# Value products three score steps behind their scores, in a fused pooling and attention layer

**Trace summary.** How to read it: one execution, slowest core, us unless ns; L and a number is a source line. 1 busy time by engine, 2 the same in 40 slices (tenths; PEclk the granted TensorE clock), 3 DMA queues, 4 the chain that set the end, 5 groups by cost and what they waited for, 6 DMA issues and landing times.

```text
span 346.5 us, 8275 instructions; the slowest of 8 cores (340.9 to 346.5 us)
## 1 busy us (share of the span) xinstructions
PE 326.6 (94%) x2512; PEld 208.5 (60%) x2512; DVE 219.8 (63%) x471; ACT 212.8 (61%) x440; POOL 66.8 (19%) x129
## 2 busy tenths in 40 slices
PE   5998689999999989999999999999999999999990
PEld 2345336877567656765677656856677556866650
DVE  1447615987888699749873888355672665165635
ACT  2588616887355854587549746667557547665624
POOL 5556302313043220022002200003000000000001
PEclk9999969999999999999999999999999999999996
DMA  7999997498505623603053002400033002300113
GB/s 142 205 183 209 197 222 121 105 199 235 165 2 174 177 67 118 216 13 124 3 175 114 1 3 85 160 2 3 0 124 121 2 3 71 112 3 0 55 69 121
DMA packets 11051, 35.53 MB, mean 103 GB/s; under 512 B 1377, under 2 KB 1905, under 8 KB 11010
## 3 DMA queue, kind: packets, MB, share of 16 engines
q1 hardware_dynamic: 8418, 27.41, 23.6%
q0 software_dynamic: 2448, 7.08, 14.1%
q10 hardware_dynamic: 144, 0.52, 0.4%
HBM read 33.70 MB, written 8.39 MB: 121 GB/s over the span
## 4 chain that ended last, share of the span: by engine, by line
PE 86%; DMA 5%; ACT 2%; issue 2%; DVE 2%; POOL 1%; DVEq 0%; ACTq 0%; POOLq 0%
PE bank L594 17%; PE bank L504 16%; PE bank L536 14%; PE bank L486 9%; PE bank L614 8%; PE bank L428 6%; DMA wag<-w_ag 4%; PE bank L457 2%; PE bank L468 2%; PE bank L416 2%; PE bank L400 2%; PE bank L559 1%; PE bank L479 1%; PE bank L622 1%; PE bank L514 1%
## 5 line engine op out<-in xcount | busy, mean ns | idle before, releaser
L727 ACT ACTIVATE pTb<-bank 128x512 bf16<-128x512 f32 x128 | 74.8, 598 | 42.2 <-PE bank L594 37.7
L594 PE MATMUL bank<-qr,keys 128*128 128x512 bf16 (+1 forms) x160 | 54.6, 357 | 0.0
L594 PE MATMUL bank<-qa,keys 128*128 128x512 bf16 (+1 forms) x160 | 54.5, 357 | 0.0
L614 PEld LDWEIGHTS bank<-Vaug,pTb 128*128 128x128 bf16 x512 | 38.1, 98 | 21.9 <-issue 1.8
L614 PE MATMUL bank<-Vaug,pTb 128*128 128x129 bf16 x512 | 48.4, 220 | 0.4 <-ACT pTd L737 0.2
L1005 POOL TENSOR_SCALAR stat<-stat 128x1 f32<-128x1 f32 (+1 forms) x31 | 10.2, 329 | 196.4 <-DVE junk L983 140.3
L486 PE MATMUL bank<-wag,xnT 128*128 128x512 bf16 x128 | 32.8, 403 | 3.8 <-DMA wag<-w_ag 3.7
L504 PE MATMUL bank<-xnT,wpi 128*128 128x256 bf16 x256 | 30.4, 273 | 0.0
L504 PE MATMUL bank<-xnT,wpg 128*128 128x256 bf16 x256 | 29.6, 273 | 0.0
L945 DVE TENSOR_TENSOR y<-bank,y 128x512 f32<-128x512 f32 x28 | 19.3, 689 | 16.0 <-PE bank L536 16.0
L536 PE MATMUL bank<-wo,poT 128*128 128x512 bf16 x112 | 28.7, 379 | 0.2 <-issue 0.2
(11 more groups left out here) (124 smaller groups left out, 559.1 us busy)
## 6 DMA issues: line engine op xcount, KB each, us to landing
xt<-x SPq DMA_DIRECT2D x15, 512.0 KB, 7.2
y<-x SPq DMA_DIRECT2D x14, 512.0 KB, 4.3
out<-y SPq DMA_DIRECT2D x14, 512.0 KB, 2.8
rot<-rot_t SPq DMA_DIRECT2D x8, 384.0 KB, 7.2
wo<-w_o POOLq DMA_DIRECT2D x4, 512.0 KB, 9.1
wag<-w_ag POOLq DMA_DIRECT2D x2, 512.0 KB, 13.3
wpg<-w_pg POOLq DMA_DIRECT2D x2, 512.0 KB, 20.7
wpi<-w_pi POOLq DMA_DIRECT2D x2, 512.0 KB, 22.9
```

What stands on the lines that cost most here:

```text
L594: ins = e.matmul(s_bank(st)[:, cols], lhsT=keys[:, half, which], rhs=of(q), start=(half == 0 and k == 0), stop=(half == 1), skip_group_che ...
L614: ins = e.matmul(o_ap(p, hp, h, i, 0, 129), lhsT=pt[:, 256 * h + 128 * i:256 * h + 128 * i + 128], rhs=Vaug[:, m, 2 * hp + h, 0:129], star ...
L727: e.activation(out=pt[:, :], in_=s[:, 0:512], func=AF.Exp, scale=SCALE).then_inc(s_ex, 1)
```

**Starting point.**

| what | value |
|---|---|
| median of 3 runs | 346.2 us (346.17 to 346.47) |
| the profiled execution | 348.16 us, span of its slowest core 346.5 us |
| cores' spans | 340.9 to 346.5 us, granted clock 0.982 to 0.995 |
| busy, share of the span | PE 94%, PEld 60%, DVE 63%, ACT 61%, POOL 19% |
| chain that ended last | PE 86%, DMA 5%, ACT 2%, issue 2%, DVE 2% |
| score matmuls (L594) | 109.1 us busy in two groups of 160 |
| value products, full steps (L614) | 48.4 us busy, 512 matmuls |

**Reference program.**

```python
s = (jnp.einsum("bqhd,bkhd->bhqk", qn, kn) + jnp.einsum("bqhd,bkd->bhqk", qr, kr)) * scale
p = jax.nn.softmax(jnp.where(mask, s, min), axis=-1)
attn = jnp.einsum("bhqk,bkhd->bqhd", p, vv)
attn_out = jax.nn.silu(attn_gate) * attn
mix = jnp.concatenate([pool_out, attn_out], axis=-1) @ w_out
return rmsnorm(h + mix, final_norm_g)
```

**Patch.** The loop that takes value products from `due` keeps three steps waiting at all times. Before, it kept three only when the oldest was step m = 0 of its pair, and two otherwise. With three instead of two left over, three value products of each group, not two, pass into the next group (`late`), or into the tail after the last group. Groups 0 and 1 have their order written out and are as they were, and no engine's code is changed.

```diff
             due.append(st)
-            while len(due) > (3 if due[0][2] == 0 else 2):
+            while len(due) > 3:
                 ev.append(("pv", due[0]))
                 if due[0][2] == 2 * p + 1:
                     ev.append(("ao",) + due[0][:2])
                 due.pop(0)
         ev += fill[at:]
         late = [("pv", st) for st in due] + [("ao", p, 1)]
```

**Estimate beforehand.** The prediction took TensorE to bound the kernel from group 2 to the tail; stalls of 2 x 1.63 + 2 x 1.4 = 6.1 us on its path gave 352.0 us, range 349.2 to 353.8, slower 0.93.

**Outcome.** Slower: a run takes 2.1% more time than it did.

| | before | after |
|---|---|---|
| median | 346.32 us (346.17 to 346.47, 4 runs) | 353.69 us (353.06 to 354.23, 4 runs) |
| ratio | | 1.0212, 95% interval 1.0194 to 1.0230 |
| profiled execution, span of its slowest core | 348.16, 346.5 us | 353.66, 352.1 us |
| cores' spans | 340.9 to 346.5 us | 347.0 to 352.1 us |

The kernel became slower by 7.4 us. On the page after, busy times are nearly those of before (PE 324.8, DVE 220.3, ACT 212.8 us), but TensorE's share of the chain that ended last has fallen from 86%.

What follows compares the result with a forecast made beforehand.

Steps and rivals of the forecast that it cites:

- the longer lag would give nothing: Group 2 to the tail: slack between exponential and value product gains almost nothing, since value products waited for ScalarE once, 0.2 us.
- about 1.63 us would be lost in each of groups 6 and 7: Change of head pair, groups 6 and 7: TensorE stands about 1.63 us each, normalisation 2.06 us less room 0.43 us.
- 2.06 us of normalisation: Time from TensorE issuing its last product, about 332.32, to the undisturbed normalisation's end, 334.38, read in the tail.
- 0.43 us of room: Group 7, after the change: time left between pair 0's last product and pair 1's first; before, 2.59 us.
- about 1.4 us would be lost in each of groups 2 and 3: Change of head pair, groups 2 and 3: about 1.4 us each, with a VectorE operation ahead of the normalisation.
- 0.86 us of room: Groups 2 and 3, after the change: one small query or value product of fill stays beside the score step.
- groups 4 and 5 would lose nothing: Change of head pair, groups 4 and 5: a projection falls into the gap, so nothing is lost.
- the stalls would lie on the path in full: Group 2 to tail: 6.1 us adds to TensorE's path; rival, later waits absorb it, about 346.0 us, same 0.04, faster 0.03.

**Why the prediction was right.**

The prediction said that TensorE would stand at the change of head pair, by 6.1 us in sum, and gave 352.0 us; 353.69 us were measured, against 346.32 before. The main cause is settled: the change takes away one of the two score steps, and in four groups all larger fill, between the last value product of a group's first head pair and the first of its second. Both write the same two output banks, and the normalisation on VectorE must have read them in between. TensorE, which has hardly any other gap in this stretch, stands for what the normalisation lacks, in groups 2, 3, 6 and 7: 5.3 us of recorded waits, 6.4 us between two marks that enclose groups 2 to 7 (the starts of the last reciprocal of group 1 and of group 7). With the pairs' last product alone back at two steps and all others at three, the kernel took 347.27 us against 347.72 us of the kernel before on the same chip (ratio 0.9991); with the last product of the first pair alone at three, 354.89 us (1.0211, the ratio of the full change).

Point by point:

- That the longer lag would give nothing, as value products waited 0.2 us for ScalarE: right. That wait, in group 4, went, and group 4 took 0.31 us less; but with only the change of pair left out of the change, the stretch was as long as before (220.73 us in both).
- That about 1.63 us would be lost in each of groups 6 and 7, 2.06 us of normalisation less 0.43 us of room: the mechanism is right and the term was too small. The distance between the score steps shows 1.83 us in group 7. The two groups together took 3.84 us more, not 3.26; 0.19 of that stays with the pairs' last products back at two steps, so it is not the stall's. Two pieces were missing. The length of the normalisation was taken from the tail, where the first reciprocal starts 0.45 us after the row of last products (332.26 to 332.71); at the change of pair it starts 0.65 us after (323.20 to 323.85). And from the end of a head's normalisation to TensorE's start it is 0.14 us (325.53 to 325.67). Against these, two of the four products run after the first head is released, about 0.1 us, and 0.05 us goes because the normalisation was counted from the last product and the room from the instruction behind it.
- Why the reciprocal comes 0.2 us later than in the tail stays open. The trace names the addition of the residual, which stands ahead of it on VectorE in groups 6 and 7, but that isn't the reason: with the projection moved into the gap VectorE had been idle for 0.57 us, and the distance was 0.65 us all the same (317.09 to 317.74). It is 0.65 to 0.67 us at the change of pair in groups 2 to 7 of every trace that has the reciprocal, the one before included, but for a single 0.81. In the kernel's text three more waits stand ahead of the first pair's reciprocal, which the second pair's, in the tail, does not have; that they take the 0.2 us was not tried.
- That about 1.4 us would be lost in each of groups 2 and 3, with 0.86 us of room and some 0.2 us for a VectorE operation ahead of the normalisation: the size is right, 1.41 and 1.46 us, but partly by luck. The reciprocal started 0.66 us after the row of last products in group 2 and 0.65 us in group 3, no later than where VectorE was idle. The 0.2 us reckoned for that operation stands in for the later start that every change of pair shows.
- That groups 4 and 5 would lose nothing, as a projection of 1.73 us falls in the gap: right, and tried: with all products at three steps and a projection moved into the gap of the other four groups too, the waits for the normalisation vanished and the stretch took 220.87 us.
- That the stalls would lie on the path in full, and not be taken up later: right. All cores show the 6.2 to 6.4 us, and from the mark in group 7 to the end it took 12.99 us before and 12.97 after.

The sum was 6.1 us. In the traces the four groups lost 6.71 us and group 4 gained 0.31, which makes 6.40. The medians differ by 7.4 us (by the interval of the ratio 6.7 to 8.0). The last microsecond lies in no stretch that the change touches, and the profiled executions don't show it: they are 5.5 us apart, since the one before took 348.16 us, 1.8 us above the median of its kernel, and its slowest core reached the mark at the end of group 1 at 112.78 us, against 112.00 after. What it is stays open; an opening that varies between executions is the nearest candidate, as 19 runs of the kernel before on one chip ranged from 346.43 to 351.15 us. It was not tried.

The normalisation's length as the size of the stall was tried by itself: without the division it takes 0.88 us instead of 1.68, and the kernel took 351.3 us, 1.0105 times the time before on that chip instead of 1.0212.

The Trainium skill, "Perfetto Trace Analysis", section "Optimization Strategy", says that the same gap coming again and again on the engine that should be full can mean too little SBUF or PSUM for the next tile. The trace agrees as far as it goes: 0.98 and 0.52 us stood at the change of pair in group 6 and again in group 7, both ahead of a write to an output bank (in PSUM) that had not yet been read. That a second set of output banks would take them away was not tried.

**What to carry to other kernels.**

A deeper software pipeline moves a consumer's last use later but leaves the next user of its buffer where it was. Before changing a lag, lay out the distance at each place where the accumulator changes hands, and compare it with the reader's whole chain, measured at that place: here the reader began 0.65 us after the last product at a change of pair, and 0.45 us after it in the tail. If such a place is short, give that one product its old lag, or put a piece of independent work behind it; the first took the loss away here, the second all but 0.14 us between the marks.

**What the runs showed that was not expected.**

- A stop of TensorE cost more here than its recorded idle time. At the change of pair in group 7 two gaps of 0.98 and 0.52 us lost 1.83 us by the distance of the score steps, some 0.16 us more for each stop. In all, 5.3 us of recorded waits stand against 6.71 us lost in the four groups that have them.
- The eight cores, which run one program, reached the mark at the end of group 1 at 107.1 to 112.8 us before and at 107.0 to 112.0 us after, but then took the same time to the mark in group 7 within 0.2 us. The slowest core is made in the opening; a change to the later groups is measured more sharply between two marks than by the whole time.
